# Turning tiles inside the stages that use them, in a two-block transformer kernel

### What is the reference?

```python
def hgrn2_mixer(p, lb, norm_g):              # the first recurrence
    ...
    def chunk_step(state, inp):
        qc, kc, vc, lfc = inp
        b = jnp.cumsum(lfc, axis=2)
        o_inter = jnp.einsum('bhtd,bhde->bhte', qc * jnp.exp(b), state)
        diff = b[:, :, :, None, :] - b[:, :, None, :, :]
        dec = jnp.where(causal, jnp.exp(jnp.minimum(diff, 0.0)), 0.0)
        att = jnp.einsum('bhtd,bhsd,bhtsd->bhts', qc, kc, dec)
        o = o_inter + jnp.einsum('bhts,bhse->bhte', att, vc)
        b_last = b[:, :, -1:, :]
        state = (jnp.exp(b_last[:, :, 0, :])[..., None] * state
                 + jnp.einsum('bhsd,bhse->bhde', kc * jnp.exp(b_last - b), vc))
        return state, o
    ...

def rwkv7_mixer(p, mu, w0, w2, a0, a2, g2, k_k, k_a, r_k, ln_w, ln_b):   # the second
    ...
    def step(state, inp):
        r_t, w_t, k_t, v_t, a_t, b_t = inp
        sa = jnp.einsum('bhij,bhj->bhi', state, a_t)
        state = (state * w_t[:, :, None, :] + sa[..., None] * b_t[:, :, None, :]
                 + v_t[..., None] * k_t[:, :, None, :])
        return state, jnp.einsum('bhij,bhj->bhi', state, r_t)
    ...
```

### What does the change do?

`to_token_major` is gone, with its four stages (two in each layer). Its turns are now done inside the stage that follows it, and all copies out of PSUM by ScalarE.

In the first recurrence's levels, TensorE turns k into banks 4 to 7 ahead of the first products, and v into the same banks behind them; ScalarE copies k ahead of the first exponential and v ahead of the second; a copy of two tiles of another part (`core.y`) moves from the start of the stage to behind the third exponential. VectorE waits for k's turns before it overwrites k's buffer.

In the masked products, the pairs used all eight banks; now ten groups (eight pairs and the two groups of the inverse) take turns at three places of two banks each (banks 0 to 5), and banks 6 and 7 take the turns, two after each of the eight pairs. The inverse's products wait for the pair that had their banks, and no longer for all pairs. The order of the four tensors changes to b, k, v, a.

```diff
--- before.py
+++ after.py
@@ -1561,35 +1561,16 @@
     return lambda m, q: a[:, m, q * P:(q + 1) * P]
 
 
-def to_token_major(core, moves):
-
-    ps = core.ps
-    n_moves = len(moves)
-    with stage(core.nc, "turned", "copied_a", "copied_v") as (block, turned, copied_a, copied_v):
-        @block.tensor
-        def _(pe):
-            for n, (src, _) in enumerate(moves):
-                for q in range(4):
-                    if n >= 2:
-                        pe.wait_ge(copied_v if n % 2 else copied_a, 4 * (n // 2 - 1) + q + 1)
-                    for m in range(3):
-                        last = pe.transpose(ps[:, 4 * (n % 2) + q, m * P:(m + 1) * P], src(m, q),
-                                            core.c("ident"))
-                    last.then_inc(turned, 1)
-
-        @block.scalar
-        def _(act):
-            for n in range(0, n_moves, 2):
-                for q in range(4):
-                    act.wait_ge(turned, 4 * n + q + 1)
-                    act.activation(moves[n][1][:, q, :], ps[:, q, 0:384], ACT.Copy).then_inc(copied_a, 1)
-
-        @block.vector
-        def _(dve):
-            for n in range(1, n_moves, 2):
-                for q in range(4):
-                    dve.wait_ge(turned, 4 * n + q + 1)
-                    dve.tensor_copy(moves[n][1][:, q, :], ps[:, 4 + q, 0:384]).then_inc(copied_v, 1)
+def turn_tokens(pe, core, bank, src, q, turned):
+
+    for m in range(3):
+        last = pe.transpose(core.ps[:, bank, m * P:(m + 1) * P], src(m, q), core.c("ident"))
+    last.then_inc(turned, 1)
+
+
+def take_tokens(act, core, bank, dst, q, x, turned, turned_out):
+    act.wait_ge(turned, x + 1)
+    act.activation(dst[:, q, :], core.ps[:, bank, 0:384], ACT.Copy).then_inc(turned_out, 1)
 
 
 def half(h):
@@ -1622,12 +1603,12 @@
     v_n, ke_n = (u[n].rearrange("p (q f) -> p q f", q=4) for n in (6, 7))
     att = u[8]
     dec = core.small[:, 32:56]
-    to_token_major(core, [(tokens_of(v), v_n), (tokens_of(three(ke)), ke_n)])
+    moves = [(tokens_of(three(ke)), ke_n), (tokens_of(v), v_n)]
 
 
     gap = [u[1], u[2], u[3]]
-    with stage(nc, "step", "gapped", "grown", "formed", "scored", "picked", "moved", "lora_g") as (
-            block, step, gapped, grown, formed, scored, picked, moved, lora_g):
+    with stage(nc, "step", "gapped", "grown", "formed", "scored", "picked", "moved", "lora_g", "turned", "turned_out") as (
+            block, step, gapped, grown, formed, scored, picked, moved, lora_g, turned, turned_out):
         @block.sync
         def _(sp):
             sp.dma_start(core.scr[:, 5, 512:512 + 384], g2[layer]).then_inc(lora_g, 16)
@@ -1642,6 +1623,9 @@
                 size = LEVELS[n]
                 cut = lambda a: a.rearrange("p (n s t) -> p n s t", s=2, t=size)
                 ref = cut(b)[:, :, 0, size - 1:size].to_broadcast([P, U3 // 2 // size, size])
+                if n == 2:
+
+                    dve.wait_ge(turned, 4)
                 if n >= 3:
 
                     dve.wait_ge(scored, n - 1)
@@ -1683,15 +1667,27 @@
 
         @block.scalar
         def _(act):
-
-            act.activation(core.y[:, 0:2, :], big[:, 0:2, :], ACT.Copy).then_inc(moved, 1)
             for n in range(len(LEVELS)):
+                if n < 2:
+                    for q in range(4):
+                        take_tokens(act, core, 4 + q, moves[n][1], q, 4 * n + q, turned, turned_out)
                 act.wait_ge(gapped, 2 * (n + 1))
                 act.activation(gap[n % 3], gap[n % 3], ACT.Exp).then_inc(grown, 1)
+                if n == 2:
+
+                    act.activation(core.y[:, 0:2, :], big[:, 0:2, :], ACT.Copy).then_inc(moved, 1)
 
         @block.tensor
         def _(pe):
+
+            for n in range(4):
+                turn_tokens(pe, core, 4 + n, moves[0][0], n, turned)
             for n in range(len(LEVELS) + 1):
+                if n == 1:
+                    for i in range(4):
+                        pe.wait_ge(turned_out, i + 1)
+                        turn_tokens(pe, core, 4 + i, moves[1][0], i, turned)
+                    pe.wait_ge(turned_out, 8)
                 if n:
                     pe.wait_ge(formed, 2 * n)
                 if n >= 2:
@@ -1976,8 +1972,8 @@
             act.activation(e_in, cum_w, ACT.Exp).then_inc(grown, 1)
 
     v_n, k_n, b_n, a_n = (s[n].rearrange("p (q f) -> p q f", q=4) for n in range(4))
-    to_token_major(core, [(tokens_of(three(v)), v_n), (tokens_of(three(k_hat)), k_n),
-                          (tokens_of(three(b_hat)), b_n), (tokens_of(three(a_flat)), a_n)])
+    moves = [(tokens_of(three(b_hat)), b_n), (tokens_of(three(k_hat)), k_n), (tokens_of(three(v)), v_n),
+             (tokens_of(three(a_flat)), a_n)]
 
 
     n_t, ka, rb, rk, inv = s[4], s[5], s[6], s[7], s[8]
@@ -1985,49 +1981,64 @@
     wide = lambda w: ps[:, :, 0:384].rearrange("p b (m w t) -> p w b m t", m=3, w=2)[:, w]
     place = lambda buf: buf.rearrange("p (b m t) -> p b m t", b=8, m=3)
     many = lambda mask, n, k=None: mask.unsqueeze(1).unsqueeze(1).to_broadcast([P, n, k or 24 // n, C])
-    with stage(nc, "made", "masked", "inverse", "step") as (block, made, masked, inverse, step):
+    with stage(nc, "made", "masked", "inverse", "step", "turned", "turned_out") as (
+            block, made, masked, inverse, step, turned, turned_out):
 
 
         pair_of = lambda buf, q: place(buf).rearrange("p (h q) m t -> p q h m t", h=2)[:, q]
-        made_pair = lambda w, q: ps[:, 2 * q:2 * q + 2, 0:384].rearrange("p h (m w t) -> p w h m t", m=3, w=2)[:, w]
+
+        made_pair = lambda w, n: ps[:, 2 * (n % 3):2 * (n % 3) + 2, 0:384].rearrange(
+            "p h (m w t) -> p w h m t", m=3, w=2)[:, w]
 
         @block.tensor
         def _(pe):
-            for n, lhs in enumerate((b_hat, k_hat)):
-                for q in range(NCH // 2):
-                    if n:
-                        pe.wait_ge(masked, 2 * (q + 1))
+            for n in range(10):
+                if n >= 3:
+                    pe.wait_ge(masked, 2 * (n - 2))
+                at = 2 * (n % 3)
+                if n < 8:
+                    lhs, q = (b_hat, k_hat)[n // 4], n % 4
                     for m in range(3):
                         for h, r in CORNERS:
                             c = 2 * q + r
-                            last = pe.matmul(ps[half(r), 2 * q + h, 128 * m:128 * (m + 1)], chunks(lhs)[half(h), m, c, :],
+                            last = pe.matmul(ps[half(r), at + h, 128 * m:128 * (m + 1)], chunks(lhs)[half(h), m, c, :],
                                              ar[half(h), :, m, c], start=True, stop=True)
-                    last.then_inc(made, 1)
-            pe.wait_ge(masked, 16)
-            for g in range(2):
-                for m in range(3):
-                    for q in (2 * g, 2 * g + 1):
-                        for h, r in CORNERS:
-                            c = 2 * q + r
-                            last = pe.matmul(ps[half(r), 2 * g + h, 192 * (q % 2) + C * m:192 * (q % 2) + C * (m + 1)], ar[half(h), 0, m, c],
-                                             chunks(b_hat)[half(h), m, c, :], start=True, stop=True)
+                else:
+                    for m in range(3):
+                        for q in (2 * (n - 8), 2 * (n - 8) + 1):
+                            for h, r in CORNERS:
+                                c = 2 * q + r
+                                last = pe.matmul(ps[half(r), at + h, 192 * (q % 2) + C * m:192 * (q % 2) + C * (m + 1)],
+                                                 ar[half(h), 0, m, c], chunks(b_hat)[half(h), m, c, :], start=True, stop=True)
                 last.then_inc(made, 1)
+                for x in (2 * n, 2 * n + 1) if n < 8 else ():
+                    if x >= 2:
+                        pe.wait_ge(turned_out, x - 1)
+                    turn_tokens(pe, core, 6 + x % 2, moves[x // 4][0], x % 4, turned)
+
+        @block.scalar
+        def _(act):
+            for x in range(16):
+                take_tokens(act, core, 6 + x % 2, moves[x // 4][1], x % 4, x, turned, turned_out)
 
         @block.vector
         def _(dve):
-            for n, (from_a, from_r) in enumerate(((n_t, rb), (ka, rk))):
-                for q in range(NCH // 2):
-                    dve.wait_ge(made, 4 * n + q + 1)
-                    dve.tensor_tensor(pair_of(from_a, q), made_pair(0, q), many(core.c("before"), 2, 3),
-                                      ALU.mult).then_inc(masked, 1)
-                    dve.tensor_tensor(pair_of(from_r, q), made_pair(1, q), many(core.c("upto"), 2, 3),
-                                      ALU.mult).then_inc(masked, 1)
+            for n in range(8):
+                from_a, from_r = ((n_t, rb), (ka, rk))[n // 4]
+                dve.wait_ge(made, n + 1)
+                dve.tensor_tensor(pair_of(from_a, n % 4), made_pair(0, n), many(core.c("before"), 2, 3),
+                                  ALU.mult).then_inc(masked, 1)
```

(7 more changed lines are left out.)

### What did one profiled run look like?

One profiled execution on the slowest core, in us unless ns is written; L12 is line 12 of the kernel. 1 busy time (PEld: TensorE's weight loads), 2 busy tenths in 40 slices (PEclk: granted clock), 3 DMA queues, 4 the chain that ended last, 5 costly groups with the idle time before them and its releaser, 6 DMA issues. The chain is left out here.

```text
span 3581.9 us, 49550 instructions
## 1 busy us (share of the span) xinstructions
PE 3363.2 (94%) x21374; PEld 2761.6 (77%) x21374; DVE 1916.6 (54%) x2703; ACT 1194.9 (33%) x1702; POOL 5.5 (0%) x6
## 2 busy tenths in 40 slices
PE   7999996779999999999996789999999998999998
PEld 5888885668788888888875768788887757878886
DVE  4434646755454445444747654443456766457475
ACT  3223433124332233223423134332233274334243
POOL 0000000000000000000000000000000000000000
PEclk9999997899999999999997889999999999999999
DMA  3323222014123232323220013122223202323232
GB/s 124 108 84 112 83 88 65 3 49 136 59 94 101 93 101 94 100 94 102 93 84 4 3 63 132 65 94 100 94 100 117 83 1 88 118 71 100 94 99 72
DMA packets 78201, 301.73 MB, mean 84 GB/s; under 512 B 8946, under 2 KB 9586, under 8 KB 77344
## 3 DMA queue, kind: packets, MB, share of 16 engines
q1 hardware_dynamic: 77984, 298.56, 24.8%
HBM read 296.40 MB, written 6.06 MB: 84 GB/s over the span
## 5 line engine op out<-in xcount | busy, mean ns | idle before, releaser
L315 DVE TENSOR_TENSOR w_lo<-ring,w_hi 128x1024 fp32r<-128x1024 f32 (+1 forms) x508 | 652.9, 1286 | 534.6 <-ACT w_hi L308 534.5
L329 PE MATMUL ps<-xa_hi,w_hi 128*128 128x512 f32 x1728 | 682.7, 395 | 32.0 <-DVE w_lo L315 29.3
L330 PE MATMUL ps<-xa_lo,w_hi 128*128 128x512 f32 x1728 | 675.7, 391 | 0.0
L331 PE MATMUL ps<-xa_hi,w_lo 128*128 128x512 f32 x1728 | 675.6, 391 | 0.0
L308 ACT ACTIVATE w_hi<-ring 128x1024 fp32r<-128x1024 f32 (+1 forms) x508 | 554.3, 1099 | 297.7 <-DMA ring<-in_ffn_in_dram 73.7
L329 PE MATMUL ps<-xb_hi,w_hi 128*128 128x512 f32 x1248 | 489.4, 392 | 0.0
L331 PE MATMUL ps<-xb_hi,w_lo 128*128 128x512 f32 x1248 | 485.8, 389 | 0.0
L330 PE MATMUL ps<-xb_lo,w_hi 128*128 128x512 f32 x1248 | 485.6, 389 | 0.0
L329 PEld LDWEIGHTS ps<-xa_hi,w_hi 128*128 128x128 f32 x1728 | 326.0, 189 | 111.3 <-DVE w_lo L315 30.1
L330 PEld LDWEIGHTS ps<-xa_lo,w_hi 128*128 128x128 f32 x1728 | 326.5, 189 | 68.5 <-issue 1.9
L331 PEld LDWEIGHTS ps<-xa_hi,w_lo 128*128 128x128 f32 x1728 | 326.2, 189 | 68.7
(11 more groups left out here) (353 smaller groups left out, 3484.8 us busy)
## 6 DMA issues: line engine op xcount, KB each, us to landing
ring<-in_ffn_in_dram SPq DMA_DIRECT2D x176, 512.0 KB, 3.4
ring<-in_ffn_out_dram SPq DMA_DIRECT2D x64, 704.0 KB, 4.0
ring<-in_mix_in_dram SPq DMA_DIRECT2D x58, 512.0 KB, 3.4
ring<-in_up_dram SPq DMA_DIRECT2D x44, 512.0 KB, 3.4
ring<-in_w_in_dram SPq DMA_DIRECT2D x22, 512.0 KB, 3.5
ring<-in_down_dram SPq DMA_DIRECT2D x16, 704.0 KB, 4.1
ring<-in_mix_out_dram SPq DMA_DIRECT2D x16, 512.0 KB, 3.5
ring<-in_xk_dram SPq DMA_DIRECT2D x16, 512.0 KB, 3.4
```

The source lines that it names most:

```text
L315: dve.tensor_tensor(core.w_lo[j][:, 0:width], core.ring[j][:, 0:width], core.w_hi[j][:, 0:width].bitcast(F32), ALU.subtract).then_inc(self ...
L329: pe.matmul(out, hi, x_hi, start=(k == 0), stop=False)
L330: pe.matmul(out, hi, x_lo, start=False, stop=False)
L331: last = pe.matmul(out, lo, x_hi, start=False, stop=(k == k_tiles - 1))
```

### What were the times without the change?

| | us |
|---|---|
| time, median of 3 runs (lowest, highest) | 3589.91 (3586.78, 3590.45) |
| profiled execution, its own time | 3583.65 |
| its span | 3581.9 |

### Did it help?

The kernel needs nearly the same time, 0.46% less.

| | before | after |
|---|---|---|
| median of 7 runs (lowest, highest), us | 3589.67 (3584.38, 3590.79) | 3573.27 (3565.09, 3578.64) |
| span of the profiled execution, us | 3581.9 | 3576.3 |
| TensorE / VectorE / ScalarE busy, us | 3363.2 / 1916.6 / 1194.9 | 3378.3 / 1906.0 / 1205.0 |

The ratio is 0.9954, 95% interval 0.9944 to 0.9965: 0.46% faster, 16.4 us between the medians. The predicted time was 3571.5 us, in a range of 3563 to 3581.

A forecast was written before the change was run, and what follows sets the result against it. The prediction took chains within each stage and the barriers between stages as the bound. Two layers of -5.2 us (first recurrence) and about -4 us (masked products) give -18.5 us: 3571.5 us, range 3563 to 3581.

The forecast's parts named there:

- The step on the first recurrence: First recurrence's levels: removing the 6.2 us turning stage, with the exponential slipping about 1.0 us, nets -5.2 us a layer.
- The second four copies: First recurrence's levels: these copies, and the products that wait for them, fit into slack of over 2 us.
- The step on the masked products: Second recurrence's masked products: 8.7 us stage removed, TensorE becomes the limit, eight pairs take 14.5 us; net -3.6 us a layer.
- drains: Masked products' pairs: an allowance beside products and turns; if smaller, the net is -4.5 us a layer instead of -3.6.
- The turns: Masked products' stage: six turns in each pair at 0.14 us, 0.86 us.
- The last products: End of the masked products' stage: 2.84 us before, after a wait; expected 1.7 to 2.8 us in a busy stream.
- The rival, TensorE staying at half clock through the mixed stream: Masked products: a pair takes about 3.1 us, the stage grows 16 us, giving 3594 us; chance of slower 0.02.

### Why was the prediction right, and where its terms were off?

The kernel went from 3589.7 to 3573.3 us (ratio 0.9954, interval 0.9944 to 0.9965), and to 3569.4 us in a second set of runs (0.9948, 0.9935 to 0.9961). The forecast was 3571.5 us.

**The main cause** is that the first recurrence's turning stage, 6.2 us in the first layer and 7.0 in the second, went under work that had to be done anyway: VectorE's memset and differences and ScalarE's wait for them. With this part of the change alone the kernel took 3576.1 us, 11.8 less than before (interval 7.5 to 16.5). With everything else of the change in place, but nothing allowed to run beside the turns in that stage, it took 3578.7 us and kept only 0.23% of the 0.52% that the whole change gave beside it. From the first turn to the first product of the next stage it took 40.7 and 41.0 us before (the two layers), 39.4 and 39.4 with the turns in the same stage but no overlap, and 34.8 and 35.6 with the whole change. So most of the gain, 3.8 to 4.6 us a layer, is overlap. The rest, 0.7 to 1.6 us against the two traces of the kernel before, is one barrier less, with the clock over the turns mixed into it.

**The step on the first recurrence** was that 6.2 us are saved in each layer and ScalarE's first exponential slips by 1.0 us behind four copies and a table load, net 5.2 us a layer. The mechanism was right: the table load of 1.28 us was in the path. The slip was right where the first twelve turns ran at half clock (0.50 granted) and took 2.79 us: in the second layer the exponential started 4.64 us into the stage, 1.06 later than before. In the first layer the clock rose during the turns (0.70 granted over them), they took 2.03 us, and the slip was 0.3 us. What was too small was the second layer's saving, 7.0 us and not 6.2. The trace shows 5.9 us net in the first layer and 5.5 in the second. The second four copies, ahead of the second exponential, were said to fit into slack: in the first layer the stage grew by no more than the exponential's slip (0.3 us), in the second by 0.5 us more than it.

**The step on the masked products** (8.7 us saved, about 5 us given back, net 3.6 us a layer) named the right limit: TensorE, with VectorE idle 0.60 us and ScalarE 0.75 us in front of each pair. ScalarE, which now does all copies, holds nothing up. Its size was off twice. A pair was put at 14.5 / 8 = 1.81 us; at full clock (1.00 granted) it takes 1.62. Products (0.7) and turns (0.86) make 1.56 of the 1.81; the other 0.25, which the net figure calls drains, was the author's estimate, and no run shows that term. In its place the rows show 0.34: 0.17 us of idle weight load at each change between 64x64 products and 128x128 turns in this stage (0.33 at half clock), also at a change where TensorE waits for no other engine. The turns were put too high, as 0.14 us for one was a mean over a stretch at clock 0.83: the weight loads of six take 0.64 us at full clock. The last products, put at 1.7 to 2.8 us, took 1.63 at a granted clock of 1.00; in the kernel before their 2.84 us were at 0.51.

What the sum left out was the clock. The first two pairs took 2.96 us each, as TensorE came out of 11.85 idle microseconds at half clock (0.51 granted). The eight pairs took 15.6 us in all, not 14.5, and the stage's net gain was 2.6 us a layer, not 3.6. With the masked products changed alone, the stage came at another time, the clock rose within the second pair (0.50 granted over the first, 0.88 over the eight), the eight pairs took 14.5 us, and the net gain was 3.7 and 4.0 us: the forecast's size, met by two errors that cancel (the pair 0.2 us too long, the half clock left out). When TensorE was kept turning a constant through that idle time, the granted clock was 1.00 from the first pair on, the pairs took 1.62 us each, and the stage was 2.4 to 2.8 us shorter in each layer. So here the granted clock was 0.51 behind the idle time and 1.00 behind the kept activity. It is less plain in the chain of states below: TensorE was busy 14.74 of 17.0 us there and the clock stayed at 0.51, and no run shows what holds it there.

**Whether the masked products' gain reaches the end is open.** With that part alone the kernel took 3587.2 us against 3587.3 (ratio 0.9999, 0.9989 to 1.0009), although the traced stage is about 8 us shorter in the two layers together. At most 3.9 us arrive by the interval of the medians, but the eleven runs fall into two groups some 8 us apart, and the median is at the edge of the gap. The traces show that unchanged code moves by as much. Against the first trace of the kernel before, the masked stage is 7.7 us shorter and the chains of states are 4.3 us longer, as that trace had the first layer's chain at full clock throughout (1.00 granted); the span is 0.8 us shorter. Against the second, the masked stage is 8.4 us shorter and the chains 1.0 us longer; the span is 5.0 us shorter. The prediction carried the stage's gain to the end unchanged, as if the clock of the code behind it were fixed; this is not shown where that part stands alone.

**The total came out near the forecast partly by luck.** The first recurrence gave 1 us more than was put down for it and the masked products 2 us less, and the unchanged code, which the sum took as fixed, moved by more than that: the two traced executions of the whole change have spans of 3576.3 and 3572.2 us, the two of the kernel before 3581.9 and 3586.1. The two parts together gave 16.4 us in the first set of runs and 18.7 in the second. The parts alone add up to 12 us; the intervals are too wide to say that together they give more than that.

**The rival, TensorE staying at half clock through the mixed stream,** did not happen in that stage behind the first two pairs. These took 2.96 us each, put at about 3.1, and their products 1.56 us instead of the 0.89 at full clock, 1.75 times and not twice as long. Something like the rival did happen further on: in the chain of states of the first layer TensorE ran at half clock (0.50 to 0.51 granted) for 20.5 us, and the chain took 54.0, 53.8 and 54.0 us (0.74, 0.77 and 0.74 granted over it) in three traces with the whole change in place (one of them with TensorE kept busy earlier). With either part alone it took 47.5 us (0.89), before 43.6 (1.00) and 46.9 (0.92). The code there is the same in all. So 6 to 10 us of what was gained ahead was given back in the executions that were traced. How often it happens in executions that weren't traced is not known. Over the seven runs the span goes with the granted clock: 3563.3 us at 0.972, 3571.5 at 0.969, 3576.3 and 3576.9 at 0.966. Why the clock falls to 0.51 for 20.5 us there with the whole change and not with its parts stays open: VectorE and ScalarE were busy for the same time in that stretch, and what is known to differ is when the chain starts.

### What carries over to other kernels?

A stage that only turns tiles is worth taking apart when the next stage starts with work of engines that the turns don't use: here the overlap gave 3.8 to 4.6 us a layer and one stage less about 1. Where the next stage already had work for the engine that took the turns, most of the stage's length came back: 8.7 us removed, 6.1 given back (5 where the clock rose sooner, in the second pair and not behind it). Before a gain of a few microseconds in a stage is counted for the kernel, look at TensorE's granted clock behind every idle stretch (0.51 behind 11.85 us here), in more than one trace of each kernel: the same code took 43.6 us at a clock of 1.00 and 54.0 at 0.74, with VectorE and ScalarE busy as long.

### What was not expected of the hardware?

TensorE alternating between 64x64 products and 128x128 turns in the masked products' stage lost 0.17 us at each change, 0.34 us for a pair, a fifth of the pair's 1.62 us.

Adding work to an idle TensorE made the stage behind it faster: 98 turns of a constant a layer, run beside VectorE's last steps, took 2.4 to 2.8 us off the next stage, whose first two pairs ran at a granted clock of 1.00 instead of 0.51. No gain of the whole kernel is shown for it.

The half-clock stretch of 20.5 us (0.50 to 0.51 granted) came at 741 to 742 us in all three traces with the whole change and in none of the five others, in code that doesn't differ. TensorE was busy for most of it: 14.74 of 17.0 us, for matmuls that took 10.9 us at full clock (1.00).
